# Picking the rows of an expert pair with the normed rows stationary

**Profile.** How to read it: one execution, slowest core, us unless ns; L and a number is a source line. 1 busy time by engine, 2 the same in 40 slices (tenths; PEclk the granted TensorE clock), 3 DMA queues, 4 the chain that set the end, 5 groups by cost and what they waited for, 6 DMA issues and landing times.

```text
span 1410.6 us, 19613 instructions
## 1 busy us (share of the span) xinstructions
PE 1375.3 (97%) x7357; PEld 602.3 (43%) x7357; DVE 467.4 (33%) x1025; ACT 285.5 (20%) x611; POOL 99.2 (7%) x220
## 2 busy tenths in 40 slices
PE   9999999999999999999999999999999999999987
PEld 4445556777754533333333333333333333333322
DVE  1115484665437432313313213132121231321314
ACT  3005434555541301001101010000101011001002
POOL 2000223434200000000000000000000000000000
PEclk9999999999999999999999999999999999999999
DMA  7336857999998699999999999999999999999995
GB/s 274 119 119 217 277 120 245 328 293 308 359 277 318 282 427 392 423 430 428 428 429 428 428 429 428 428 429 427 429 429 427 429 429 428 429 428 428 429 427 241
DMA packets 75516, 509.39 MB, mean 361 GB/s; under 512 B 19114, under 2 KB 25746, under 8 KB 46130
## 3 DMA queue, kind: packets, MB, share of 16 engines
q1 hardware_dynamic: 60978, 476.30, 83.1%
q0 software_dynamic: 13472, 28.87, 6.4%
q10 hardware_dynamic: 1024, 3.67, 0.7%
HBM read 502.29 MB, written 10.62 MB: 364 GB/s over the span
## 4 chain that ended last, share of the span: by engine, by line
PE 78%; DMA 17%; issue 2%; DVE 2%; ACT 1%; SPq 1%; DVEq 0%; POOL 0%; POOLq 0%; ACTq 0%
PE PS L1510 25%; PE PS L1540 11%; DMA arena<-in_w_gate_up 10%; PE PS L1480 6%; PE PS L367 5%; DMA arena<-in_w_down 5%; PE PS L2232 4%; PE PS L1472 4%; PE PS L630 3%; PE PS L616 3%; PE PS L1367 2%; PE PS L1179 2%; PE PS L382 1%; DMA arena<-in_cache_diff_k 1%; PE PS L1527 1%
## 5 line engine op out<-in xcount | busy, mean ns | idle before, releaser
L1510 PE MATMUL PS<-arena 128*64 128x512 f32 x2048 | 455.8, 595 | 12.2 <-DMA arena<-in_w_gate_up 12.1
L1510 PEld LDWEIGHTS PS<-arena 128*64 128x64 f32 x2048 | 141.5, 137 | 293.6 <-issue 263.8
L1540 PE MATMUL PS<-arena 128*64 128x512 f32 x1024 | 227.1, 594 | 2.7 <-DMA arena<-in_w_down 2.6
L1974 DVE TENSOR_SCALAR arena<-PS 128x512 f32<-128x512 f32 x32 | 22.1, 691 | 444.2 <-PE PS L1519 443.2
L1540 PEld LDWEIGHTS PS<-arena 128*64 128x64 f32 x1024 | 71.6, 137 | 150.7 <-issue 143.5
L1480 PE MATMUL PS<-arena 128*128 128x512 f32 (+1 forms) x180 | 84.2, 608 | 0.0
L1472 PE MATMUL PS<-arena 128*128 128x512 f32 (+1 forms) x192 | 79.4, 617 | 4.5 <-ACT arena L1680 3.7
L367 PE MATMUL PS<-arena 128*128 128x512 f32 (+1 forms) x192 | 77.3, 562 | 1.3 <-DMA arena<-in_w_in 1.3
L1891 DVE TENSOR_TENSOR arena<-PS,arena 128x512 f32<-128x512 f32 (+1 forms) x33 | 22.0, 671 | 167.2 <-PE PS L1488 166.7
L1328 POOL COPY arena<-arena 96x64 bf16 (+1 forms) x34 | 7.9, 234 | 985.8 <-PE PS L1547 941.2
L1665 ACT ACTIVATE arena<-arena 128x512 f32<-128x512 f32 x32 | 20.1, 630 | 266.3 <-DVE arena L1974 266.3
(11 more groups left out here) (299 smaller groups left out, 1271.2 us busy)
## 6 DMA issues: line engine op xcount, KB each, us to landing
arena<-in_w_gate_up SPq DMA_DIRECT2D x128, 2048.0 KB, 20.0
arena<-in_w_down SPq DMA_DIRECT2D x62, 2048.0 KB, 21.8
arena<-in_cache_diff_k SPq DMA_DIRECT2D x64, 256.0 KB, 6.1
arena<-in_cache_diff_v POOLq DMA_DIRECT2D x64, 256.0 KB, 5.1
arena<-in_w_in SPq DMA_DIRECT2D x7, 2048.0 KB, 12.6
arena<-in_cache_cmp_kv POOLq DMA_DIRECT2D x64, 128.0 KB, 3.9
arena<-in_cache_sel_kv SPq DMA_DIRECT2D x64, 128.0 KB, 7.0
arena<-in_w_out SPq DMA_DIRECT2D x1, 4096.0 KB, 14.2
```

Source lines behind the costliest of these rows:

```text
L1510: last = nc.tensor.matmul(bank(2 + role + 2 * u)[64 * h:64 * h + 64], hTm[:, k, BS * u:BS * u + BS], rows[:, D * role + 512 * h:D * role + ...
L1540: last = nc.tensor.matmul(bank(6 + u)[64 * h:64 * h + 64], aT[u][:, c % 4, 64 * (c // 4):64 * (c // 4) + 64], down_w[u][c // 4][:, c % 4, ...
L1974: st(V.tensor_scalar(g1, bank(2 + 2 * u), LIM, None, ALU.min), g1_ready)
```

**Old kernel.**

| what | before |
|---|---|
| median of 3 runs | 1412.5 us (1412.35 to 1417.41) |
| the profiled execution's own time | 1412.28 us |
| its span | 1410.6 us |
| TensorE matmul busy (PE) | 1375.3 us, 97% of the span |
| TensorE weight load busy (PEld) | 602.3 us, 43% |
| VectorE (DVE) / ScalarE (ACT) / GpSimd (POOL) busy | 467.4 / 285.5 / 99.2 us |
| bytes moved by DMA | 509.39 MB, mean 361 GB/s |

**Task.**

```python
def moe_ffn(h, w_router, b_router, w_gate_up, b_gate_up, w_down, b_down):
    n, d = h.shape                                   # 320 tokens, D_MODEL 1024
    ...
    top_val, top_idx = lax.top_k(logits, TOP_K)      # 4 of 32 experts
    ...
    h_ext = jnp.concatenate([h, jnp.zeros((1, d), h.dtype)], axis=0)
    xb = h_ext[row_token].reshape(n_blocks, EXPERT_BLOCK, d)

    def expert_block(args):
        x_e, e = args
        gu = x_e @ w_gate_up[e] + b_gate_up[e]
        gate = jnp.minimum(gu[:, :D_FF], SWIGLU_LIMIT)
        up = jnp.clip(gu[:, D_FF:], -SWIGLU_LIMIT, SWIGLU_LIMIT)
        act = (up + 1.0) * gate * jax.nn.sigmoid(SWIGLU_ALPHA * gate)
        return act @ w_down[e] + b_down[e]
    ...
```

**Modification.** The pick of each later pair takes the form of `first_pick`: `hn` is the stationary operand in pieces of 128 columns, `pick` the moving one, and the output comes out as columns of the pair's rows turned. The copy to `hg`, the eight transpositions and two semaphores are gone. All of it stands where the pick stood, ahead of the down product.

```diff
@@ buffers and semaphores
-        hg, hTm = at(31232, D), at(26112, KD, 2 * BS)
+        hTm = at(26112, KD, 2 * BS)
-        pick_ready, pick_full, hg_ready = sem("pick_ready"), sem("pick_full"), sem("hg_ready")
+        pick_ready = sem("pick_ready")
@@ TensorE
             def picked(p):
 
                 pe.wait_ge(pick_ready, p + 3)
-                for t in range(3):
-                    for h in range(2):
-                        last = nc.tensor.matmul(bank(h), pick[0:ROWS[t], t], hn[t][0:ROWS[t], 512 * h:512 * h + 512], start=(t == 0), stop=(t == 2))
-                last.then_inc(pick_full, 1)
-
-            def rows_t(p):
-
                 for k in range(KD):
-                    if k % 4 == 0:
-                        pe.wait_ge(hg_ready, p * 2 + (k // 4 - 1))
-                    last = nc.tensor.transpose(bank(k // 4)[:, 128 * (k % 4):128 * (k % 4) + 128], hg[:, 128 * k:128 * k + 128], ident)
+                    for t in range(3):
+                        last = nc.tensor.matmul(bank(k // 4)[:, 128 * (k % 4):128 * (k % 4) + 128], hn[t][0:ROWS[t], 128 * k:128 * k + 128], pick[0:ROWS[t], t],
+                                                start=(t == 0), stop=(t == 2))
                 last.then_inc(x_tp, 1)
@@ def pair(i)
                 picked(i + 1)
                 down(i - 1, 1)
-                rows_t(i + 1)
                 combine_first(i)
@@ first pair
-            down(0, 0, {3: marks_and_rows, 6: lambda: rows_t(1)})
+            down(0, 0, {3: marks_and_rows})
@@ ScalarE
-            def picked_out(p):
-
-                act.wait_ge(pick_full, p)
-                past(act, x_tp, p)
-                for h in range(2):
-                    A(hg[:, 512 * h:512 * h + 512], bank(h), ACT.Copy).then_inc(hg_ready, 1)
-
@@ (both calls of picked_out)
-            picked_out(1)
-                picked_out(i + 1)
@@ VectorE, next_pick
-                dve.wait_ge(pick_full, p - 1)
```

**Predicted.** The weight stream was taken to bound the expert loop, so PE's gain of 5 to 12 us would mostly become waiting; only the stream's gap counted: 1412.5 - 0.9 = 1411.6 us, range 1409.0 to 1414.0.

**Effect.** Run time went up by 1.9%.

The changed kernel takes 1440.86 us (median of 4, 1436.85 to 1446.12) where the kernel before takes 1412.63 us (median of 4); the ratio, taken from the means of the four, is 1.0193, with a 95% interval of 1.0157 to 1.0229 (from the medians it is 1.0200). The four executions fall into two groups. Two took 1436.85 and 1437.05 us at a mean granted clock of 0.998, two took 1444.67 and 1446.12 us at 0.993 and 0.992. The profile is of the longest, 1446.12 us with a span of 1444.5 us. At full clock the changed kernel takes 1436.95 us, 24.3 us more than the kernel before.

The account below looks back on a forecast made before the run.

Parts of the forecast that it names:

- The step that failed first: Expert loop, each pair's new pick: 48 records take 6.4 us by busy time, sized from pair 0's records.
- winning 0.3 to 0.8 us a pair: PE in the expert loop: 6.70 us removed against about 6.4 added, a gain of 5 to 12 us over 15 pairs.
- A second term: PE in each pair: removing eight transposition records saves 1.09 us, part of the 6.70 us taken out.
- A further step that failed: Expert loop: weight stream sets the pace, picks 58.73 us apart against 58.8 us to load two experts at 428 GB/s.
- a real gain would have been swallowed: Expert loop: nearly all of PE's 5 to 12 us gain becomes longer waiting for weights, the stream being no shorter.
- The rival that was named: Picks: 48 weight loads do not hide, about 0.19 us each for 0.13; pick 9.1 us, kernel near 1417; no separate chance.
- The gap in the stream: Between 530 and 540 us, DMA share 0.80: queue waits two microseconds behind pair 1's pick; shortening it gives 0.9 us.

**Why the prediction was wrong.**

**The main cause is the change of row height inside the pick.** The forecast was 1411.6 us. The new pick takes the three token tiles in turn for each of eight column pieces, and the third tile has 64 rows while the others have 128. Each change of height costs TensorE 0.193 us, and there are 15 in a pick. With the same 24 products (48 records of the trace) ordered by tile, with one change, the pick fell from 8.45 to 5.75 us and the kernel took 1413.3 us beside 1413.7 us for the kernel before; with the order of the changed kernel, but the third tile replaced by the first, 128 rows high (which leaves rows out of the result), it took 5.55 us, and the kernel 1412.5 us. The changed kernel took 1440.9 us, or 1436.95 us at full clock. The Trainium skill, page TensorEngine Tiling (Array Packing), section Tiling Modes, lists tiles of 64 by 128 beside the whole array and says: "Changing tiling mode (not just tile) drains the TensorE". If the 64-row operand runs in such a mode, as the 64*128 beside its records suggests, then by that rule one of them between two of 128 rows makes two drains; the distances of 0.20 and 0.21 us in place of 0.112 us at each change agree with it. The runs show the cost of a change, not what the engine does in it.

**The step that failed first: the new pick was sized at 6.4 us from the pick of pair 0.** That one has the same 48 records, and its sixteen records of full height in 2.03 us and eight of half height in 1.16 us were read rightly. But it takes each tile by itself, so none of these groups holds a change of height. The price was carried to an order that the model did not have: 8.45 us measured, 2.05 us more than the term. Instead of winning 0.3 to 0.8 us a pair against the 6.56 us that pick and transpositions had taken by the chain (5.54 and 1.02), TensorE lost 1.9 on these terms.

**A second term was wrong: the transpositions, booked as 1.09 us saved, had cost nothing in the loop.** The eight transpositions stood between the down product and the spread of results, and while they ran ScalarE copied the rows that the spread needs. With them gone the spread waits 1.28 us a turn where it had waited 0.26. From the end of the down product, its bias included, to the start of the spread the chain shows 1.27 us in both kernels, with the transpositions or without them. The waits of TensorE (total us, times, longest us) show it over the loop, first before, then after:

```profile
PE PS L1510 <- DMA arena<-in_w_gate_up: 12.1, 17, 1.2
PE PS L1472 <- ACT arena L1680: 3.7, 14, 0.3
PE PS L1540 <- DMA arena<-in_w_down: 2.6, 3, 1.2
```

```profile
PE PS L1472 <- ACT arena L1665: 18.0, 14, 1.3
```

1.9 us of pick and 1.0 us of wait are the 2.9 us by which a turn grew, from 56.19 to 59.11 us; it is also simply the new pick against the old, 8.45 against 5.54 us. With half of the pick put behind the down product the wait was gone, the turn 57.76 us, and the kernel took 1418 to 1422 us at full clock where the changed kernel takes 1437. With the pick ordered by tile the wait of 1.28 us remained, the turn was 56.40 us, 0.2 us longer than before, and the kernel was as fast as the one before: without the changes of height this term costs nothing at the end.

**A further step that failed: that the stream of weights sets the pace throughout.** It was read from one late stretch, where picks stand 58.73 us apart, and from a DMA share of 1.01. Full DMA engines were read as a limit. But they are as full where TensorE does not wait at all, as in this stretch of the kernel before (us; then busy us of PE, PEld, DVE, ACT, POOL, PEclk, DMA share, GB/s):

```profile
580.00:600.00 20.00, 20.00 (x92) 6.87 (x92) 9.14 (x23) 2.41 (x4) 0.23 (x1) 1.00 1.01 429
```

In seven of the 13 turns between the first and the last pick of its loop, picks stand 56.19 us apart (to 0.01 us), 2.6 us less than a pair of experts takes to load at 428 GB/s (58.8 us). There TensorE set the pace and drew on weights loaded ahead. (It came by these twice: ahead of the loop, and about 970 us, where the fixed order of loads changes and eight pieces of gate and up are asked for in a row, without the two of down between them. That this change gave the second lead is read from the order of issues and was not tested.) What the 13 turns took beyond 56.19 us each was the slack: 742.09 - 13 x 56.19 = 11.6 us. A loss of 2.92 us in each is 37.9 us, so the stretch grew by 26.3 us, and 4.5 us came back behind it. A turn of 59.11 us is longer than the loading of a pair, so in the changed kernel TensorE sets the pace in every turn, and its gate and up and down products never wait for weights in the loop. Whether a real gain would have been swallowed, as was forecast, no run shows: even with the pick at 5.75 or 5.55 us, TensorE's own turn was not shorter than before (56.40 and 56.21 us against 56.19), since the wait for ScalarE took back what the pick gave.

**The rival that was named had nearly the right size of pick and the wrong price.** It gave 9.1 us for a pick whose weight loads do not hide, and 1417 us for the kernel. The measured pick was 8.45 us, but not because 48 loads fail to hide: in groups of one height the same loads keep up with a record every 0.112 us. That the size came near is luck. And with the stream held for the limit, it was priced at 4.5 us where the changed kernel lost 24.3 us at full clock.

**The gap in the stream, from which the forecast took 0.9 us,** is real: there the queue waits for the down product that stands behind the pick of pair 1. Between 526 and 545 us the DMA share is 0.89 in the kernel before, where that pick and its transpositions take 6.56 us; 0.95 with all picks ordered by tile, where it takes 5.75 us; and 0.81 with all so ordered but this one, which takes 8.45 us. The last two differ by 2.7 us of full stream, as the picks do, and it reached the end (3.1 us): the one kernel took 1413.28 us beside 1413.73 us for the kernel before, the other 1416.8 us at full clock beside 1414.18 us. The forecast gain of 0.9 us itself is too small for these runs; with all picks ordered by tile the ratio to the kernel before was 1.0000, with an interval of 0.9989 to 1.0010.

**Part of the loss was the clock: 3.9 us of the median.** In the profiled execution the granted clock fell from 1.00 to 0.50 (2.4 to 1.2 GHz) at 526.4 us, after 24 short records that mark the slots and six of the pick of pair 1, with PE shown as busy without a gap, and rose again at 543.5 us inside the down product. That pick then took 14.23 us and not 8.45. In the two kernels besides this one that kept the 15 changes in that pick, 6 of 14 executions had a mean clock of 0.992 to 0.995, and took some 7 to 9 us longer than the others; in the changed kernel 2 of 4 did, by 8.4 us. In the three kernels whose pick of pair 1 had one change or none, all 24 executions stood at 0.996 or more, and so did the 32 executions of the kernel before that ran beside these. The changes of height in that one pick were enough to bring it on, as far as mean clocks tell it; what makes it come in one execution and not in the next stays open.

**What to carry to other kernels.**

When a matmul's cost is taken from a row of the same trace, take the order of its neighbours with it: a product of 64 rows between products of 128 cost 2 x 0.19 us here, and putting the tile of another height outermost took nearly all of that away. Before a saving or a loss is called absorbed, compare the lengths of all turns, not of one late turn, with the time that the stream needs for one; here the slack was 11.6 us over 13 turns, and the loss beyond it counted in full. And look at whether a removed instruction had stood in a wait: then taking it out gives nothing.

**What the runs showed of the hardware.**

- A change between 128 and 64 rows of the stationary operand costs 0.193 us: 2.70 us for 14 changes and 2.90 us for 15. A float32 record of 128 columns, two to a product, otherwise follows the last after 0.112 us, with 128 rows and with 64.
- Half height is hardly cheaper. In one pick of the changed kernel weight loads of 64 rows took 184 ns on average and those of 128 rows 190, both 128 columns wide; loads 64 columns wide took 137 ns. The Trainium skill, page TensorE: Matmul & The Clock Gate, section LDWEIGHTS (loading the stationary operand), says that the loaded columns set the time and not the rows; the trace agrees.
- The granted clock can stand at 0.50 while PE shows as busy without a gap (17.10 us of 17.10), and fall with PE shown as busy for all of the 26.4 us before.
